# The first transfers of a weight-streaming kernel: whole slabs and a whole x instead of halves

## The chip, the cores and the metric

One Trainium2 chip. The kernel is one program that runs on 8 cores at once, each with its own tokens and its own copy of the inputs. The metric is the device time in microseconds of the slowest core.

## What is computed

The reference is one layer of a hybrid trunk for 512 prompt tokens and 32 sample tokens of width 1024, in float32:

```
xn = rmsnorm(x) * g
z  = xn @ W_in                       # 1024 x 7168: u, v, B, C, h, gate_A, gate_B
u, v = gelu(u), layernorm(gelu(v));  a = u * (tril(W_s) v + b_s)
bconv = B * causal_conv3(C * h)
m  = sigmoid(gate_A) * (a @ W_pA) + sigmoid(gate_B) * (bconv @ W_pB)
x  = x + m @ W_o
x  = x + (silu(y @ W_gate) * (y @ W_up)) @ W_down      # y = rmsnorm(x), inner width 2816
return rmsnorm(x), new conv rows, new v rows
```

## The kernel before

Each core owns 72 tokens (and takes in up to 56 more that its mixing needs), and so few tokens make the weights the load: every core streams all weight matrices once. The host cuts them into 73 slabs (`ORDER`), each 128 partitions x 2048 float32, 1 MB, in the order in which they are used. In memory a slab's rows lie 9216 bytes apart (`PITCH`), of which 8192 are data.

A slab goes through four hands.

- SP (L323 to L345) issues its DMA into one of six buffers of `w_raw` (`RAW = 6`). From slab 6 on, SP first waits (L338) until DVE has made the low part of the slab that used the buffer before. All transfers of slabs and of x stand in SP's one queue, in program order.
- ACT (`high_piece`, L571) casts it into `w_hi` (L578), one of four ring slots.
- DVE (`low_piece`, L730) subtracts that from the raw slab into `w_lo` (L733), which also frees the raw buffer.
- PE (`products`, L354) multiplies: per 128 rows three matmuls, high x high (L369), low x high (L370) and high x low (L374).

ACT and DVE work in pieces: `pieces(n)` is 4 for slabs 0 and 1 and for the last three, 2 for the others. Transfers are a separate number: `transfers(n)` (L163) is 2 for those same slabs, so that each half of 4 KB a row has its own semaphore and its own landing, and 1 for the others, whose rows are 8 KB. The very last slab comes in four transfers.

At the start the order is this. SP issues the first half of x (L330, 2 KB rows), the first half of slab 0, the second half of x, the second half of slab 0, then slab 1 in halves, then whole slabs. ACT waits for x's first half (L628), makes the first four tiles of `xg_hi` (L630, which loads a function table first), casts two pieces of slab 0, then the same for the second halves (L627 to L633), then slab 1, then slab 2. DVE follows it: four tiles of `xg_lo` (L786), two pieces, and again (L783 to L789). It then waits for PE to have turned x (L792) and takes its statistics (L793).

PE starts with `turn_tokens(0)` (L487): it waits for `ident_ready` (L494), the identity matrix that POOL makes with a memset and an affine select (L967, L969), and for x's first half, and transposes four tiles of x. Then come the first four row blocks of the first column block, `turn_tokens(1)` for the second half of x, and the rest. POOL then loads the small inputs and later spreads three rows over the partitions (L991 to L997).

The last wait of a slab's issue, in code:

```
before = n - RAW
if i < transfers(before):
    sp.wait_ge(raw_loaded[slot][i], 16 * loads_to(before, i))
sp.wait_ge(lo_ready, pieces_to(before - 1) + (i + 1) * pieces(before) // transfers(n))
```

Of the kernel before, what the change touches and what calls it, by code (L numbers as in the profile page):

```python
# [16 lines left out]
P = 128  # L17
# [11 lines left out]
KD = D // P  # L29
W = 512  # L30
KS = 4
# [108 lines left out]
FIRST_FINE, LAST_FINE = 2, SLABS - 3  # L140


def pieces(n):
    return 4 if n < FIRST_FINE or n >= LAST_FINE else 2


def pieces_to(n):

    return sum(pieces(s) for s in range(n + 1))


def piece_at(n, piece):
    size = SLAB // pieces(n)
    return slice(piece * size, (piece + 1) * size)
# [7 lines left out]

def transfers(n):  # L163

    return 2 if n < FIRST_FINE or n >= LAST_FINE else 1


def loads_to(n, i):

    return sum(transfers(s) > i for s in range(n % RAW, n + 1, RAW))  # L170
# [15 lines left out]
def trunk_kernel(nc, slabs, x_t, cols, ws_t, bs_rows, ln_g, ln_b, norm_final, y_out, conv_out, v_out):  # L186
    ctx = ExitStack()
    with ctx:
        def sb(name, shape, dt=F32):
            return ctx.enter_context(nc.sbuf_tensor(name, shape, dt))  # L190
# [5 lines left out]
        xt = sb("xt", [P, KD, P])  # L196
# [58 lines left out]
        def sem(name):  # L255
            return ctx.enter_context(nc.semaphore(name))

        raw_loaded = [[sem(f"raw_loaded{n}_{i}") for i in range(2)] for n in range(RAW)]
        last_loaded = [sem(f"last_loaded{i}") for i in range(2)]
        xt_loaded = [sem(f"xt_loaded{i}") for i in range(2)]  # L260
        cols_loaded = sem("cols_loaded")
        x_turned, x_kept = sem("x_turned"), sem("x_kept")
        ws_loaded, bs_loaded, gf_loaded = sem("ws_loaded"), sem("bs_loaded"), sem("gf_loaded")
# [48 lines left out]
        def half(n):  # L312
            return slice(n * W, (n + 1) * W)
# [9 lines left out]
        @block.sync  # L323
        def _(sp):
            for n in range(SLABS):
                slot = n % RAW
                for i in range(2):
                    if n == 0:

                        sp.dma_start(xt[:, i * KS:(i + 1) * KS, :].rearrange("p k n -> p (k n)"), x_t[i]).then_inc(xt_loaded[i], 16)  # L330
                    if i >= transfers(n):
                        continue
                    if n >= RAW:
# [5 lines that stand above are left out]
                    at, size, loaded = i * SLAB // 2, SLAB // transfers(n), raw_loaded[slot][i]  # L339
                    if n < SLABS - 1:  # L340
                        sp.dma_start(w_raw[:, slot, at:at + size], slabs[n][:, at:at + size]).then_inc(loaded, 16)  # L341
                    else:

                        sp.dma_start(w_raw[:, slot, at:at + W], slabs[n][:, at:at + W]).then_inc(last_loaded[i], 16)
                        sp.dma_start(w_raw[:, slot, at + W:at + 2 * W], slabs[n][:, at + W:at + 2 * W]).then_inc(loaded, 16)  # L345
            sp.wait_ge(y_made, 1)
            sp.dma_start(y_out[:, half(1)], y[:, half(1)]).then_inc(y_stored, 16)
            sp.wait_ge(v_stored, 16)
            sp.wait_ge(conv_stored, 32)
            sp.wait_ge(y_stored, 32)  # L350

        @block.tensor
        def _(pe):
# [28 lines left out]
            def down(n):  # L382
                size = SLAB // pieces(n)
                for piece in range(pieces(n)):
                    tiles = [(k, *final(part), c) for k, part, c in units(n) if c // size == piece]
                    pe.wait_ge(hi_ready, pieces_to(n - 1) + piece + 1)
                    for k, _, out, c in tiles:
                        at = slice(c, c + out.shape[1])
                        pe.matmul(out, h_hi[:, k], w_hi[:, n % RING, at], start=False, stop=False)  # L389
                        pe.matmul(out, h_lo[:, k], w_hi[:, n % RING, at], start=False, stop=False)  # L390
                    pe.wait_ge(lo_ready, pieces_to(n - 1) + piece + 1)
                    for k, _, out, c in tiles:
                        at = slice(c, c + out.shape[1])
                        done = pe.matmul(out, h_hi[:, k], w_lo[:, n % RING, at], start=False, stop=k == KF - 1)  # L394
                    if (piece + 1) * size % (SLAB // 2) == 0:
                        done.then_inc(half_used if (n, piece) != (SLABS - 1, pieces(n) - 1) else acc_done, 1)
# [89 lines left out]

            def turn_tokens(n):  # L487

                pe.wait_ge(xt_loaded[n], 16)
                for j in range(KS):  # L490
                    last = pe.transpose(turn_ps[:, n, j * P:(j + 1) * P], xt[:, n * KS + j, :], ident[:])  # L491
                last.then_inc(x_turned, 1)

            pe.wait_ge(ident_ready, 1)  # L494
            turn_tokens(0)
            for name in IN_ORDER:
                between = (lambda: turn_tokens(1)) if name == IN_ORDER[0] else None
                whole(name, in_slab(name), xg_hi, xg_lo, rows_of.get(name[:-1], OWN), between)
                if name in behind:
                    behind[name]()  # L500
# [67 lines left out]
        def _(act):  # L568
            made = [0]

            def high_piece(s, piece):  # L571
                at = piece_at(s, piece)
                if s == SLABS - 1 and piece % 2 == 0:
                    act.wait_ge(last_loaded[piece // 2], 16)
                else:
                    i = 2 * piece // pieces(s) if transfers(s) == 2 else 0
                    act.wait_ge(raw_loaded[s % RAW][i], 16 * loads_to(s, i))
                act.copy(w_hi[:, s % RING, at], w_raw[:, s % RAW, at]).then_inc(hi_ready, 1)  # L578
# [46 lines left out]
            act.dma_start(col[:], cols).then_inc(cols_loaded, 16)  # L625
            act.wait_ge(cols_loaded, 16)
            for n in range(2):  # L627
                act.wait_ge(xt_loaded[n], 16)  # L628
                for k in range(n * KS, (n + 1) * KS):
                    act.activation(xg_hi[:, k, :], xt[:, k, :], ACT.Copy,  # L630
                                   scale=col[:, NORM_MIX + k:NORM_MIX + k + 1]).then_inc(x_hi, 1)
                for piece in range(n * pieces(0) // 2, (n + 1) * pieces(0) // 2):
                    high_piece(0, piece)  # L633
# [470 lines left out]
```

## Time and profile before

| | |
|---|---|
| time, median of 3 runs | 250.0 us (248.98 to 251.04) |
| the profiled execution | 250.3 us, span 248.6 us on its slowest core, core 3 |
| spans of the eight cores | 245.5 to 248.6 us |
| TensorE clock granted, mean | 0.986 to 0.992 |
| PE busy, share of the span | 219.0 us, 88% |
| DVE busy | 209.8 us, 84% |
| ACT busy | 178.0 us, 72% |
| moved by DMA | 77.95 MB, 314 GB/s over the span |

The profile shows one execution on the slowest core. Its engines are all busy most of the time and the DMA queue nearly all of the time, so the shares alone name no bound; the waits and the landings, stretch by stretch, have to be read. Slabs are not named in the trace: they are counted by SP's issues of L341, in order.

### The profile page before, as it was taken

The page shows a single profiled execution, that of the slowest core. Times are in us where ns is not written, and L with a number is a line of the kernel's source. Part 1 is how long each engine was busy: PE and PEld are TensorE (multiplying, and loading weights), DVE is VectorE, ACT ScalarE, POOL GpSimd, SP SyncE. Part 2 cuts the span into 40 slices and gives each one's busy share as a digit, 9 for nine tenths or more (in the row PEclk, how much of TensorE's full clock was granted, in tenths as well). Part 3 has the DMA queues.
Part 4 walks back from the last instruction along what each step waited for, and adds up shares of the span by engine and source line. Part 5 has one row for each costly group of instructions (what it writes and reads, how often), then busy time and mean ns, then how long its engine had stood idle before and what let it go on. Part 6 is the DMA issues. An engine that isn't in the chain of part 4 may idle for free.

```text
span 248.6 us, 3043 instructions; the slowest of 8 cores (245.5 to 248.6 us)
## 1 busy us (share of the span) xinstructions
PE 219.0 (88%) x1058; PEld 143.5 (58%) x1058; DVE 209.8 (84%) x258; ACT 178.0 (72%) x228; POOL 13.9 (6%) x20
## 2 busy tenths in 40 slices
PE   0039999996999899999999988999999999999991
PEld 0037745553676466666665554566666669566990
DVE  0742989999899999989997999999898988869972
ACT  3660998795392698888674887976967775788852
POOL 0031409001010000000000000000000000000000
PEclk9999999998999999999999999999999999999999
DMA  5999999999999899999999999999999999999911
GB/s 141 265 355 306 351 337 341 339 347 322 322 324 349 285 290 310 331 349 339 341 341 352 348 332 347 336 347 339 340 328 316 341 347 347 340 343 324 339 44 47
DMA packets 12438, 77.95 MB, mean 314 GB/s; under 512 B 1708, under 2 KB 1708, under 8 KB 3720
## 3 DMA queue, kind: packets, MB, share of 16 engines
q1 hardware_dynamic: 11892, 77.22, 92.1%
q0 software_dynamic: 304, 0.36, 0.7%
q10 hardware_dynamic: 228, 0.18, 0.3%
q8 instruction: 8, 0.13, 0.2%
q14 instruction: 6, 0.05, 0.1%
HBM read 77.42 MB, written 0.34 MB: 313 GB/s over the span
## 4 chain that ended last, share of the span: by engine, by line
PE 48%; DVE 21%; DMA 21%; ACT 4%; issue 2%; SPq 2%; ACTq 0%
DMA w_raw<-in_slabs_dram 21%; DVE w_lo L733 15%; PE z L374 14%; PE z L369 13%; PE z L370 13%; ACT w_hi L578 2%; SPq L341 2%; PE acc L394 2%; PE acc L389 1%; PE acc L390 1%; PE z L390 1%; PE turn_ps L443 1%; PE z L394 1%; PE z L389 1%; DVE stats L764 1%
## 5 line engine op out<-in xcount | busy, mean ns | idle before, releaser
L733 DVE TENSOR_TENSOR w_lo<-w_raw,w_hi 128x1024 fp32r<-128x1024 f32 (+1 forms) x156 | 174.8, 1171 | 15.9 <-ACT w_hi L578 15.1
L578 ACT CAST w_hi<-w_raw 128x1024 fp32r<-128x1024 f32 (+1 forms) x156 | 145.7, 994 | 21.2 <-DMA w_raw<-in_slabs_dram 20.7
L369 PE MATMUL z<-w_hi,act_hi 128*72 128x512 f32 (+2 forms) x144 | 58.8, 408 | 0.8 <-ACT w_hi L578 0.4
L370 PE MATMUL z<-w_hi,act_lo 128*72 128x512 f32 (+2 forms) x144 | 58.0, 403 | 0.0
L374 PE MATMUL z<-w_lo,act_hi 128*72 128x512 f32 (+2 forms) x144 | 47.5, 407 | 4.7 <-DVE w_lo L733 4.5
L369 PE MATMUL z<-w_hi,a_hi 128*72 128x512 f32 (+1 forms) x112 | 42.0, 380 | 0.0
L370 PE MATMUL z<-w_hi,a_lo 128*72 128x512 f32 (+1 forms) x112 | 41.7, 377 | 0.0
L374 PE MATMUL z<-w_lo,a_hi 128*72 128x512 f32 (+1 forms) x112 | 32.7, 379 | 1.7 <-DVE w_lo L733 1.7
L374 PEld LDWEIGHTS z<-w_lo,act_hi 128*72 128x72 f32 (+2 forms) x144 | 21.4, 153 | 19.7 <-DVE w_lo L733 8.5
L369 PEld LDWEIGHTS z<-w_hi,act_hi 128*72 128x72 f32 (+2 forms) x144 | 22.1, 153 | 13.4 <-ACT w_hi L578 1.3
L370 PEld LDWEIGHTS z<-w_hi,act_lo 128*72 128x72 f32 (+2 forms) x144 | 22.0, 153 | 11.2 <-issue 0.4
L374 PEld LDWEIGHTS z<-w_lo,a_hi 128*72 128x72 f32 x112 | 15.3, 141 | 11.3 <-DVE w_lo L733 3.4
L370 PEld LDWEIGHTS z<-w_hi,a_lo 128*72 128x72 f32 x112 | 15.9, 142 | 8.2
L369 PEld LDWEIGHTS z<-w_hi,a_hi 128*72 128x72 f32 x112 | 15.8, 141 | 8.2
L491 PE MATMUL turn_ps<-ident,xt 128*128 128x128 f32 x8 | 1.7, 353 | 16.5 <-POOL ident L969 16.5
L389 PE MATMUL acc<-w_hi,act_hi 128*72 128x512 f32 (+1 forms) x44 | 14.4, 344 | 0.3 <-ACT w_hi L578 0.3
L390 PE MATMUL acc<-w_hi,act_lo 128*72 128x512 f32 (+1 forms) x44 | 14.1, 337 | 0.0
L491 PEld LDWEIGHTS turn_ps<-ident,xt 128*128 128x128 f32 x8 | 1.2, 181 | 16.7 <-POOL ident L969 16.5
L394 PE MATMUL acc<-w_lo,act_hi 128*72 128x512 f32 (+1 forms) x44 | 10.6, 339 | 0.1
L611 ACT CAST act_hi<-turn_ps 128x288 fp32r<-128x288 f32 (+1 forms) x8 | 3.1, 383 | 9.4 <-PE turn_ps L443 9.4
L604 ACT ACT_TABLE_LOAD x3 | 3.8, 1283 | 6.1 <-DVE msq L769 6.1
L389 PEld LDWEIGHTS acc<-w_hi,act_hi 128*72 128x72 f32 x44 | 6.2, 141 | 2.7 <-ACT w_hi L578 0.8
(112 smaller groups left out, 142.2 us busy)
## 6 DMA issues: line engine op xcount, KB each, us to landing
w_raw<-in_slabs_dram SPq DMA_DIRECT2D x68, 1024.0 KB, 11.8
w_raw<-in_slabs_dram SPq DMA_DIRECT2D x8, 512.0 KB, 12.7
w_raw<-in_slabs_dram SPq DMA_DIRECT2D x4, 256.0 KB, 13.2
xt<-in_x_t_dram SPq DMA_DIRECT2D x2, 256.0 KB, 5.3
ws<-in_ws_t_dram POOLq DMA_DIRECT2D x1, 288.0 KB, 8.4
out_y_dram<-u SPq DMA_DIRECT2D x1, 144.0 KB
out_y_dram<-u ACTq DMA_DIRECT2D x1, 144.0 KB
col<-in_cols_dram ACTq DMA_DIRECT2D x1, 36.0 KB, 3.4
```

Of the source, the lines that this page charges most:

```text
L341: sp.dma_start(w_raw[:, slot, at:at + size], slabs[n][:, at:at + size]).then_inc(loaded, 16)
L369: pe.matmul(out, hi[:, k], w_hi[:, n % RING, c], start=k == first_k, stop=False)
L370: pe.matmul(out, lo[:, k], w_hi[:, n % RING, c], start=False, stop=False)
L374: done = pe.matmul(out, hi[:, k], w_lo[:, n % RING, c], start=False, stop=k == last_k)
L389: pe.matmul(out, h_hi[:, k], w_hi[:, n % RING, at], start=False, stop=False)
L390: pe.matmul(out, h_lo[:, k], w_hi[:, n % RING, at], start=False, stop=False)
L394: done = pe.matmul(out, h_hi[:, k], w_lo[:, n % RING, at], start=False, stop=k == KF - 1)
L491: last = pe.transpose(turn_ps[:, n, j * P:(j + 1) * P], xt[:, n * KS + j, :], ident[:])
L578: act.copy(w_hi[:, s % RING, at], w_raw[:, s % RAW, at]).then_inc(hi_ready, 1)
L604: act.activation(root[:], src, ACT.Sqrt, bias=eps[:, 0:1]).then_inc(root_ready, 1)
L611: act.copy(pair(t)[0], src).then_inc(split_hi, 1)
L733: dve.tensor_tensor(w_lo[:, s % RING, at], w_raw[:, s % RAW, at], fbits(w_hi[:, s % RING, at]), ALU.subtract).then_inc(lo_ready, 1)
```

## The change

`transfers(n)` no longer gives two transfers for the first two slabs, and x has one semaphore and one transfer, with the host laying it out so that each partition's row is one run of 4 KB. The pieces in which ACT and DVE work stay as they are.

```diff
 def transfers(n):
-    return 2 if n < FIRST_FINE or n >= LAST_FINE else 1
+    return 2 if n >= LAST_FINE else 1
...
-        xt_loaded = [sem(f"xt_loaded{i}") for i in range(2)]
+        xt_loaded = sem("xt_loaded")
...
                 slot = n % RAW
+                if n == 0:
+
+                    sp.dma_start(xt[:].rearrange("p k n -> p (k n)"), x_t).then_inc(xt_loaded, 16)
                 for i in range(2):
-                    if n == 0:
-
-                        sp.dma_start(xt[:, i * KS:(i + 1) * KS, :].rearrange("p k n -> p (k n)"), x_t[i]).then_inc(xt_loaded[i], 16)
                     if i >= transfers(n):
                         continue
...
             def turn_tokens(n):
 
-                pe.wait_ge(xt_loaded[n], 16)
+                pe.wait_ge(xt_loaded, 16)
...
             for n in range(2):
-                act.wait_ge(xt_loaded[n], 16)
+                act.wait_ge(xt_loaded, 16)
...
-            "x_t": rows.T.reshape(2, KS, P, P).transpose(0, 2, 1, 3).reshape(2, P, -1),
+            "x_t": rows.T.reshape(KD, P, P).transpose(1, 0, 2).reshape(P, -1),
```

## Rows read from the trace of the kernel before

**Rows 1.** The cores: span and mean granted clock

```profile
core 3: 248.6 us, clock 0.991
core 4: 245.5 us, clock 0.991
```

**Rows 2.** Windows, core 3: busy time by engine, PE clock, DMA share, GB/s

```profile
2.00:4.00 2.00, 0.00 (x0) 0.00 (x0) 0.00 (x0) 0.00 (x0) 0.00 (x0) 1.00 0.83 244
4.00:6.00 2.00, 0.00 (x0) 0.00 (x0) 0.10 (x1) 1.89 (x4) 0.00 (x0) 1.00 0.87 166
6.00:8.00 2.00, 0.00 (x0) 0.00 (x0) 1.06 (x4) 0.67 (x3) 0.00 (x0) 1.00 1.01 217
8.00:10.00 2.00, 0.00 (x0) 0.00 (x0) 1.31 (x3) 1.94 (x5) 0.00 (x0) 1.00 0.99 274
10.00:12.00 2.00, 0.00 (x0) 0.00 (x0) 1.88 (x6) 1.61 (x4) 0.00 (x0) 1.00 1.01 297
...
30.00:40.00 10.00, 9.46 (x40) 5.65 (x40) 8.55 (x7) 9.99 (x13) 2.60 (x2) 1.00 1.00 338
```

**Rows 3.** Waits, core 3, first 40 us: total, times, longest (us)

```profile
PE turn_ps L491 <- POOL ident L969: 16.5, 1, 16.5
...
POOL ident L969 <- issue: 15.2, 1, 15.2
POOL lng L991 <- issue: 9.6, 1, 9.6
```

**Rows 4.** Waits, first 20 us, core 0 (first line) and core 4

```profile
PE turn_ps L491 <- POOL ident L969: 14.5, 1, 14.5
...
PE turn_ps L491 <- POOL ident L969: 12.9, 1, 12.9
...
POOL ident L969 <- issue: 11.2, 1, 11.2
```

**Rows 5.** SP's issues up to slab 25, its landing: core 3; then core 0, core 4

```profile
L341 SPq DMA_DIRECT2D w_raw<-in_slabs_dram x28: 327/328/1352, 1.2 to 85.5; - x28
...
DMA to landing us min/median/max: 6.2/6.2/6.2
...
83.53 2.60 SPq L341 DMA_DIRECT2D w_raw<-in_slabs_dram  x2
...
80.79 5.24 SPq L341 DMA_DIRECT2D w_raw<-in_slabs_dram  x3
```

**Rows 6.** Line L578's idle time, core 3: at 29:60, then at 120:236

```profile
  DMA w_raw<-in_slabs_dram: 1.1, 1
...
  DMA w_raw<-in_slabs_dram: 14.5, 17
```

**Rows 7.** Issue to landing, core 3: slab 0's second half (issued 2.17); slab 7

```profile
DMA to landing us min/median/max: 8.3/8.3/8.3
...
DMA to landing us min/median/max: 18.5/18.5/18.5
```

**Rows 8.** Timeline, core 3: start, duration (us), engine, line, idle before

```profile
4.10 1.28 ACT L630 ACT_TABLE_LOAD   x1 [4.10 <-DMA xt<-in_x_t_dram]
5.40 1.28 ACT L630 ACTIVATE act_hi<-xt,col 128x128 fp32r<-128x128 f32 x4
...
12.58 2.40 ACT L578 CAST w_hi<-w_raw 128x512 fp32r<-128x512 f32 x4 [0.93 <-DMA w_raw<-in_slabs_dram]
...
13.23 2.56 DVE L733 TENSOR_TENSOR w_lo<-w_raw,w_hi 128x512 fp32r<-128x512 f32 x4 [0.78 <-ACT w_hi L578]
17.25 0.78 PE L369 MATMUL z<-w_hi,act_hi 128*128 128x512 f32 x1
22.98 0.70 DVE L793 BATCH_NORM_STATS2 stats<-turn_ps 128x6 f32<-128x512 f32 x1 [7.20 <-PE turn_ps L491]
```

**Rows 9.** Windows, core 3, near the end: same columns

```profile
228.00:230.00 2.00, 2.00 (x19) 2.00 (x18) 2.00 (x2) 1.69 (x4) 0.00 (x0) 1.00 0.96 309
230.00:232.00 2.00, 2.00 (x19) 2.00 (x18) 2.00 (x4) 1.94 (x3) 0.00 (x0) 1.00 0.95 340
```

## The prediction

> **What bounds the kernel now.** I read the page's span first, then the cores, then what each engine waits for at the start, and last the landings in three stretches. The profiled execution has a span of 248.6 us on its slowest core, core 3; its device time was 250.3 us, so 1.7 us lie around the span. The other cores end up to 3.1 us sooner: core 4 needs 245.5 [rows 1]. They run the same program on the same slab sizes, so whatever sets core 3 back sets the time.
>
> At the start the transfers crawl. Between 2 and 12 us they move 244, 166, 217, 274 and 297 GB/s in stretches of 2 us, together 2 us x 1198 GB/s = 2.4 MB, where 338 GB/s is what 8 KB rows reach at 30 to 40 us [rows 2]. This is the stretch that the change touches. But PE does not work yet: its first instruction, the turning of x, waits until 16.5 us for the identity matrix. POOL writes that matrix with an affine select (L969), and POOL itself has been idle for 15.2 us before it, waiting for nothing that the profile shows [rows 3]. The same view has a second wait of this kind, 9.6 us before the first partition broadcast (L991).
>
> Does that start decide the end? Follow slab 25, the 28th issue of L341 on SP, at 85.5 us on core 3: 69.0 us after PE's start. It waits for slab 19's buffer, so for DVE and whatever feeds it. Core 0 starts at 14.5 and issues it at 83.5, core 4 starts at 12.9 and issues it at 80.8 [rows 4, 5]: 69.0 and 67.9 us. Taken from the same two views, all eight cores lie between 67.9 and 69.3 us, though their starts lie 3.8 us apart. On core 3 the slab then lands 6.2 us after its issue [rows 5], where slab 7 took 18.5 [rows 7]: by then almost nothing is queued ahead of it. So up to about 85 us the slowest core is paced by computing, counted from the identity. ACT's casts between 29 and 60 us wait for a landing once, for 1.1 us; between 120 and 236 us they wait 17 times, 14.5 us together [rows 6]. From slab 25 on the transfers set the pace: 248.6 - 85.5 = 163.1 us on core 3, 245.5 - 80.8 = 164.7 on core 4. The end is therefore PE's start, which the identity sets, plus 69, plus 163 to 165 us.
>
> **What the change costs and brings, part by part.** *Bytes and issues.* The bytes stay. SP issues three DMAs fewer, so slab 2 and those behind it are issued some 3 x 0.33 = 1.0 us sooner (the median issue takes 328 ns [rows 5]). That gains nothing: they stand in a queue (slab 7 waited 18.5 us from issue to landing, of which its own 1 MB at 338 GB/s needs 3.1).
>
> *x.* Its first half lands at 4.1 us and ACT starts there [rows 8]. As one transfer it has 256 KB more ahead of its landing: 1.1 us at 244 GB/s, 1.6 at 166. So it lands at 5.2 to 5.7; I take 5.4 us, as the second rate falls in its stretch only towards the end. ACT's table load and first four activations (1.28 us each) then end at 8.0.
>
> *Slab 0.* The second half landed at 2.2 + 8.3 = 10.5 us [rows 7]. The whole slab has the same bytes ahead of it as that second half had, so it lands at 10.5 if the rate stays and sooner if it rises; I take the late value, the hostile one. Four pieces take ACT 2.4 us [rows 8]. So it casts two to 11.7, takes four activations to 13.0, casts two more to 14.2 and slab 1's four to 16.6. Before, it was done at 15.0. DVE follows, ending 0.8 us after it as now (13.23 + 2.56 against 12.58 + 2.40 [rows 8]): slab 1's low parts are done at 17.4 instead of 15.8.
>
> *What hides that.* On core 3 the first product starts at 17.25 [rows 8], and its high and low part would be there by 11.8: 5.4 us of cover. DVE's next work, the statistics of x at 22.98, waits for PE: 5.6 us of cover. Slab 2 comes next on ACT and is wanted only after PE has been through slabs 0 and 1. On core 4, whose PE starts at 12.9 and needs its first product some 0.8 later, 1.9 us remain. Slabs 6 and 7 wait for the low parts of slabs 0 and 1, so SP issues them some 2 us later, behind slabs that are still queued. So I cost the coarser landings at nothing; with the cover gone, each us late would move PE's start by one us.
>
> *The rate.* Nothing before shows 8 KB rows at the start, so I bound it. If the slow start is the rows' fault, 2.4 MB at 338 GB/s need 7.1 us instead of 10: the stream runs 2.9 us ahead. If it is the start itself, the nearest row is the kernel's last slabs, halves with the same 4 KB rows: 309 and 340 GB/s at 228 to 232 us [rows 9], mean 325, which makes 0.3 us of the same bytes. I take the low end: the same row size was nearly as fast there. A loss in rate has no row.
>
> [...]
>
> *What a lead is worth.* On core 3 nothing, whichever end holds: slab 25 is issued when DVE has slab 19 done, and that is 69 us after the identity. A lead of 2.9 us only empties the queue sooner. It may help cores that start sooner, such as core 4, and they are not the slowest.
>
> *The identity.* The change does not touch it; only its surroundings on the HBM change. The first wait is 11.2 us on core 4 and 15.2 on core 3 [rows 3, 4], the second 9.6, beside 8 KB rows at over 300 GB/s. Shortest and longest bound what other traffic could do: between about 5.6 us less and 4.0 us more. I take no change, as the stream's queue is full in both versions (DMA share near 1 from 6 us on [rows 2]).
>
> The Trainium skill (GPSIMD Engine Reference, Instruction dispatch) puts the first call of a freshly loaded GpSimd kernel at about 6 us with no instruction visible. Were it so, the identity would stand near 7 us and slab 0's landing would hold PE instead; the trace has 9.6 and 15.2, so this sum goes by the rows.
>
> The sum for core 3: 248.6 + 0 (issues) + 0 (coarser landings, hidden) + 0 (lead, absorbed) + 0 (identity) = 248.6, and 250.3 with what lies around; the median of the runs shown is 250.0, and on its scale the forecast is 250.0.
>
> **The rivals.** *B, the identity comes sooner.* If POOL's first wait falls to the second's 9.6 us, the identity stands at about 11 us and slab 0 starts PE near 12, as on core 4. For it: the first wait lies in the stretch of small rows, the second in one of large rows. Against it: they are different instructions, and the waits differ by 4.0 us among cores with identical rows. The slowest core then ends like core 4, 245.5 + 1.7 = 247.2 us.
>
> *C, slower: the identity comes later.* If POOL's wait and the transfers share something and the larger rows take more of it, the wait grows. For it: both are slow at the same time. Against it: the second wait is the shortest and has the fullest stream beside it. The price is one for one; it counts as slower from 2.5 us on, and the spread between cores, 4.0 us, gives 254.0.
>
> *D, the whole lead reaches the end.* For it: from 120 us on ACT waits for landings. Against it: 69 us on every core between identity and slab 25. It would give 250.0 - 2.9 = 247.1 us.
>
> **How the numbers follow.** The forecast has 0.62, B 0.19, D 0.06, C 0.13. One per cent, about what a measurement of this kernel can tell from no change, is 2.5 us. The forecast falls within it; B and D lie beyond it on the fast side, but a partial B would not, so: faster 0.23, same 0.64, slower 0.13. The range runs from 246.9, which takes in B and D, to 252.0, two us of a later identity; about 0.13 is left out above and little below. The forecast alone is 249.0 to 251.2.
>
> **What would show it.** In the profile of the changed kernel: x landing near 5.4 us and slab 0 near 10.5 or sooner; POOL's first wait still 11 to 15 us; PE's first wait ended by the identity and not by a landing; slab 25 issued 68 to 69 us after it. The rate between 6 and 12 us tells the two ends of its bound apart. The forecast is wrong if the identity moves by over 2.5 us on the slowest core, or if slab 25 keeps less than 67 us from it, which would mean that landings paced the first 85 us after all.

## The result and the profile after

| | before | after |
|---|---|---|
| median of 17 runs each | 250.0 us | 251.96 us (250.79 to 254.06) |
| ratio of the times | | 1.0073, 95% interval 1.0053 to 1.0094 |
| profiled execution, device time | 250.3 us | 251.13 us |
| its span, slowest core | 248.6 us, core 3 | 249.4 us, core 4 |

The change makes the kernel 0.7% slower. That is less than one per cent, but the interval excludes no change, and the forecast had neither the sign nor the reason. Medians are of all runs, but a ratio leaves out those in which a die ran at a lower granted clock, so it need not be the quotient of the medians. Below, lines of the changed kernel count one higher than before: L970 is the affine select that was L969.

The cores of the changed kernel, span and mean granted clock, against [rows 1]:

```profile
core 0: 246.2 us, clock 0.989
core 1: 248.4 us, clock 0.988
core 2: 249.0 us, clock 0.987
core 3: 246.1 us, clock 0.994
core 4: 249.4 us, clock 1.000
core 5: 245.0 us, clock 0.989
core 6: 246.8 us, clock 0.987
core 7: 246.2 us, clock 0.990
```

There are two groups now: cores 1, 2 and 4 with 248.4 to 249.4 us, and five with 245.0 to 246.8. The clock does not divide them; core 4 has the highest. Their first waits do. Waits of core 4 in the first 40 us (total, times, longest), against [rows 3]:

```profile
PE turn_ps L492 <- POOL ident L970: 17.8, 1, 17.8
...
POOL ident L970 <- issue: 13.6, 1, 13.6
POOL lng L992 <- issue: 9.6, 1, 9.6
...
DVE stats L794 <- PE turn_ps L492: 6.9, 1, 6.9
ACT L631 <- DMA xt<-in_x_t_dram: 6.0, 1, 6.0
```

PE still starts when the identity is there, but the sum of POOL's part no longer works out. Before, on core 3, POOL sat still for 15.2 us and PE began at 16.5. Now POOL sits still for 13.6 us, less than then, and PE begins at 17.8. The missing time lies in the select itself. The timeline of core 4 from 10 us (start, duration, engine, line, operation; idle before in brackets), against [rows 8]:

```profile
11.01 1.14 ACT L579 CAST w_hi<-w_raw 128x512 fp32r<-128x512 f32 x2 [2.39 <-DMA w_raw<-in_slabs_dram]
11.66 1.29 DVE L734 TENSOR_TENSOR w_lo<-w_raw,w_hi 128x512 fp32r<-128x512 f32 x2 [2.65 <-ACT w_hi L579]
12.05 1.27 ACT L631 ACTIVATE act_hi<-xt,col 128x128 fp32r<-128x128 f32 x4
12.87 1.13 DVE L787 SCALAR_TENSOR_TENSOR act_lo<-xt,col,act_hi 128x128 fp32r<-128x128 f32 x4
13.23 3.20 ACT L579 CAST w_hi<-w_raw 128x512 fp32r<-128x512 f32 x6
13.92 3.69 DVE L734 TENSOR_TENSOR w_lo<-w_raw,w_hi 128x512 fp32r<-128x512 f32 x6
14.60 3.17 POOL L970 TENSOR_SCALAR_AFFINE_SELECT ident<-ident 128x128 f32<-128x128 f32 x1 [13.61 <-issue]
...
17.82 0.90 PE L492 MATMUL turn_ps<-ident,xt 128*128 128x128 f32 x3 [17.82 <-POOL ident L970]
```

The select lasts 3.17 us; before, the same instruction took 0.28 us on core 3 and at most 0.73 on any of the eight. It ends at 17.77. DVE's six low parts run without a gap from 13.92 to 17.61, and 0.16 us after the last of them the select is done. On core 1 DVE ends at 17.42 and the select at 17.57, on core 2 at 17.49 and 17.64. PE starts at 17.6 to 17.8 us on these three cores, at 13.8 to 15.4 on the other five (mean 14.8); their spans differ by the same 2.9 us (mean 248.9 against 246.1).

Core 5, the fastest, in the same views:

```profile
10.38 1.13 DVE L787 SCALAR_TENSOR_TENSOR act_lo<-xt,col,act_hi 128x128 fp32r<-128x128 f32 x4
11.43 3.87 DVE L734 TENSOR_TENSOR w_lo<-w_raw,w_hi 128x512 fp32r<-128x512 f32 x6
...
14.34 0.42 POOL L970 TENSOR_SCALAR_AFFINE_SELECT ident<-ident 128x128 f32<-128x128 f32 x1 [13.34 <-issue]
```

Its x landed at 4.9 us, that of core 4 at 6.0; DVE began the same six 2.5 us sooner and was nearly through when POOL came. Its six take 3.87 us instead of 3.69: there is a hole of under 0.1 us before slab 1's first, and one instruction is 0.1 us longer while the select goes by.

The transfers, in windows of core 4 (busy time by engine, PE clock, DMA share, GB/s), against [rows 2]:

```profile
2.00:4.00 2.00, 0.00 (x0) 0.00 (x0) 0.00 (x0) 0.00 (x0) 0.00 (x0) 1.00 0.70 200
4.00:6.00 2.00, 0.00 (x0) 0.00 (x0) 0.00 (x0) 0.00 (x0) 0.00 (x0) 1.00 1.01 257
6.00:8.00 2.00, 0.00 (x0) 0.00 (x0) 0.15 (x1) 1.94 (x4) 0.00 (x0) 1.00 0.96 233
8.00:10.00 2.00, 0.00 (x0) 0.00 (x0) 1.01 (x4) 0.62 (x3) 0.00 (x0) 1.00 0.96 266
10.00:12.00 2.00, 0.00 (x0) 0.00 (x0) 0.34 (x1) 0.99 (x2) 0.00 (x0) 1.00 0.96 307
```

They sum to 2 us x 1263 GB/s = 2.53 MB where it was 2.40: 0.4 us of lead at 324 GB/s, the rate of this core at 30 to 40 us. The start crawls nearly as before. (That sets one core after beside another before; over all eight cores slab 5 lands at 27.6 us in the mean, where it was 28.1.) Further on, SP's issue of slab 25:

```profile
85.64 2.60 SPq L342 DMA_DIRECT2D w_raw<-in_slabs_dram  x2
```

That is 67.8 us after PE's start; before it was 69.0 and 67.9 [rows 4, 5]. ACT's casts wait for landings 16.8 us, 21 times, between 120 and 236 us, where it was 14.5 and 17 [rows 6].

### The profile page after: what moved, and what is told of

Same layout as the page of the kernel before. It is cut to its first block, busy times and chain, and to the rows that moved or that the text cites. A ratio compares the mean times of both kernels' runs of the same rounds, so it can differ in the third digit from the quotient of the medians.

```text
span 249.4 us, 3040 instructions; the slowest of 8 cores (245.0 to 249.4 us)
## 1 busy us (share of the span) xinstructions
PE 217.9 (87%) x1058; PEld 142.6 (57%) x1058; DVE 209.5 (84%) x258; ACT 177.4 (71%) x228; POOL 16.9 (7%) x20
## 4 chain that ended last, share of the span: by engine, by line
PE 42%; DVE 29%; DMA 12%; issue 8%; ACT 5%; POOL 1%; ACTq 0%; POOLq 0%; SPq 0%
DVE w_lo L734 21%; DMA w_raw<-in_slabs_dram 12%; PE z L375 11%; PE z L370 11%; PE z L371 11%; ACT w_hi L579 2%; PE acc L395 2%; POOL ident L970 1%; PE acc L390 1%; PE acc L391 1%; PE z L391 1%; PE z L395 1%; PE z L390 1%; DVE stats L765 1%; PE turn_ps L444 1%
## 5 line engine op out<-in xcount | busy, mean ns | idle before, releaser
L734 DVE TENSOR_TENSOR w_lo<-w_raw,w_hi 128x1024 fp32r<-128x1024 f32 (+1 forms) x156 | 174.9, 1171 | 15.8 <-ACT w_hi L579 15.0
L375 PE MATMUL z<-w_lo,act_hi 128*72 128x512 f32 (+2 forms) x144 | 47.0, 403 | 4.9 <-DVE w_lo L734 4.7
L370 PEld LDWEIGHTS z<-w_hi,a_hi 128*72 128x72 f32 x112 | 15.8, 141 | 8.2
L492 PE MATMUL turn_ps<-ident,xt 128*128 128x128 f32 x8 | 1.8, 358 | 17.8 <-POOL ident L970 17.8
L492 PEld LDWEIGHTS turn_ps<-ident,xt 128*128 128x128 f32 x8 | 1.3, 194 | 18.1 <-POOL ident L970 17.8
L395 PE MATMUL acc<-w_lo,act_hi 128*72 128x512 f32 (+1 forms) x44 | 10.6, 340 | 0.1
L787 DVE SCALAR_TENSOR_TENSOR act_lo<-xt,col,act_hi 128x128 fp32r<-128x128 f32 x8 | 2.3, 348 | 7.9 <-ACT act_hi L631 7.9
## 6 DMA issues: line engine op xcount, KB each, us to landing
w_raw<-in_slabs_dram SPq DMA_DIRECT2D x70, 1024.0 KB, 12.3
w_raw<-in_slabs_dram SPq DMA_DIRECT2D x4, 512.0 KB, 14.5
w_raw<-in_slabs_dram SPq DMA_DIRECT2D x4, 256.0 KB, 12.3
```

The lines of the kernel that those rows point to most:

```text
L370: pe.matmul(out, hi[:, k], w_hi[:, n % RING, c], start=k == first_k, stop=False)
L375: done = pe.matmul(out, hi[:, k], w_lo[:, n % RING, c], start=False, stop=k == last_k)
L734: dve.tensor_tensor(w_lo[:, s % RING, at], w_raw[:, s % RAW, at], fbits(w_hi[:, s % RING, at]), ALU.subtract).then_inc(lo_ready, 1)
```

## The experiments

They ran on three other chips, on which the kernel before takes 253.9 to 254.2 us, so each ratio is to the kernel before on the same chip. "PE starts" are those of the eight cores in one profiled execution.

**Which part of the change?** x whole, the slabs in halves:

```diff
-    return 2 if n >= LAST_FINE else 1
+    return 2 if n < FIRST_FINE or n >= LAST_FINE else 1
```

> One part alone: x comes whole with 4 KB rows, slabs 0 and 1 stay in halves. Theory T (larger rows beside POOL's first wait lengthen the wait and the affine select, so that PE starts later on the slowest core): x is a fifth of the early bytes, so little of the 1.9 us shows: 250.0 to 250.7 us, latest PE start at 16 to 17 us. Rival R (the later landing delays ACT and DVE, and that reaches the end): x lands 1 to 2 us later and ACT starts as much later, so most of the loss is here: 251 to 252 us with PE's start unchanged.

Measured: 254.09 us, ratio 0.9997 (0.9970 to 1.0024). PE starts 14.7 to 16.2 us, the select 0.74 us at most.

The kernel before with `transfers` of the changed one, so slabs 0 and 1 whole and x in halves:

> The other part alone: slabs 0 and 1 come whole with 8 KB rows, x in halves. T: most of the loss is here: 251.0 to 252.0 us, latest PE start at 17 to 18 us. R: the high and low parts of slab 0's first half come 2.5 us later, hidden behind PE's start: 250.0 to 250.5 us, PE start unchanged.

Measured: 254.00 us, ratio 0.9994 (0.9969 to 1.0018). PE starts 13.5 to 15.6 us, the select 0.80 us at most. Neither part alone shows a cost, and in neither is a select held; the two intervals reach 1.0024 and 1.0018, so by the times alone a small part of the loss could still be in one of them.

The kernel before with slabs 0 to 5 in halves:

```diff
-    return 2 if n < FIRST_FINE or n >= LAST_FINE else 1
+    return 2 if n < RAW or n >= LAST_FINE else 1
```

> The opposite of the change: slabs 0 to 5, all that is issued without a wait, come in halves with 4 KB rows, x in halves as before. T: no 8 KB row runs beside POOL's first wait, so it is shorter or the same: latest PE start at 15 to 16.5 us, 249.0 to 250.0 us. R: the landings of slabs 0 and 1 are those of before: 250.0 us, PE start as before.

Measured: 255.10 us, ratio 1.0038 (1.0011 to 1.0065), with PE starts of 13.1 to 15.45 us. So four further slabs in halves cost 1 us (the mean core's span rises by 0.84 us, over 12 runs), with no late identity. If that is the transfers' rate, it is some 0.2 us per MB, and 2.5 MB made whole bring half a us; this is an estimate, as the rate itself was not told apart from the extra issues and waits.

**Is the slow start the rows, POOL, or neither?** The changed kernel, with SP holding back every slab until the identity is there:

```diff
+                    sp.wait_ge(ident_ready, 1)
```

> The changed kernel, but SP issues no slab before POOL has the identity; x and the small columns alone move before that. T: POOL's first wait is stretched by the transfers; without them it falls well below the 11 to 15 us seen so far, to 9 us or less on every core, and PE's first wait ends there. If the wait is POOL's own (rival S), it stays at 12 to 15 us. The slabs start late by design, so the time rises in both cases by about the time that SP waits, and only the wait is read.

Measured: 263.02 us, one execution. POOL's timeline and the windows of core 0:

```profile
10.50 0.28 POOL L971 TENSOR_SCALAR_AFFINE_SELECT ident<-ident 128x128 f32<-128x128 f32 x1 [9.50 <-issue]
```

```profile
12.00:14.00 2.00, 0.00 (x0) 0.00 (x0) 0.00 (x0) 0.00 (x0) 1.73 (x4) 1.00 0.79 262
14.00:16.00 2.00, 0.00 (x0) 0.00 (x0) 0.00 (x0) 0.00 (x0) 0.00 (x0) 1.00 1.10 350
16.00:18.00 2.00, 0.99 (x2) 0.77 (x3) 1.01 (x2) 1.67 (x5) 0.00 (x0) 1.00 0.86 201
18.00:20.00 2.00, 2.00 (x6) 1.60 (x6) 2.00 (x7) 1.68 (x5) 0.00 (x0) 1.00 1.13 269
20.00:22.00 2.00, 2.00 (x6) 1.52 (x6) 0.53 (x1) 0.00 (x0) 0.91 (x2) 1.00 0.90 254
```

With only x under way POOL is still for 9.5 us on core 0 and its select takes 0.28 us on all eight cores. The select starts at 10.6 us in the mean over the cores, against 14.2 in the profile before, and 14.0 to 14.8 in those of the three kernels above, which ran on the same chip. So in this kernel the traffic lengthens POOL's wait, by some 3.5 us. And the stream starts slowly with 8 KB rows too, and after POOL's first wait is over: 201 to 269 GB/s in four of its first five stretches.

**Does the loss come back?** The changed kernel once more, on one of these chips:

> The changed kernel itself, timed beside the kernel before on the chip of the other runs of this call. Theory T (POOL's first wait and affine select last longer beside the larger rows, PE starts later on the slowest core): 1.0 to 2.0 us over the kernel before, latest PE start 17 to 18 us. Rival N: either part alone moved nothing (254.1 and 254.0 against 254.0), so both together move nothing on such a chip: within 0.5 us of the kernel before, PE start as in it.

Measured: 254.84 us, ratio 1.0032 (1.0013 to 1.0050). Cores 2 and 4 have selects of 3.12 and 2.08 us, PE starts at 18.4 and 18.6 and the longest spans, 252.7 and 251.8 us. Over 12 runs of it and 35 of the kernel before, the slowest core of a run averages 253.2 against 252.4 us, but the fastest 248.8 against 249.3: the change pulls the cores apart.

And one profiled execution of the kernel before:

> The kernel before, for its profile on the chip of this call. Theory T2 (the end is the later of two: PE's start plus some 235 us, and the stream of transfers): PE's starts lie at 13 to 16.5 us, the affine select takes under 1 us on every core.

Measured: 254.97 us; PE starts 13.4 to 15.7 us, the select 0.59 us at most.

**What is a later or an earlier identity worth?** The kernel before, with POOL filling three tiles before it reports the identity:

```diff
-                               pattern=[[-1, P]], channel_multiplier=1).then_inc(ident_ready, 1)
+                               pattern=[[-1, P]], channel_multiplier=1).then_inc(zero_set, 1)
+            pool.wait_ge(zero_set, 2)
+            pool.memset(lng[:], 0.0).then_inc(zero_set, 1)
+            pool.wait_ge(zero_set, 3)
+            pool.memset(lnb[:], 0.0).then_inc(zero_set, 1)
+            pool.wait_ge(zero_set, 4)
+            pool.memset(gf[:], 0.0).then_inc(ident_ready, 1)
```

> The kernel before, but POOL fills three tiles of 128 x 1024 between the affine select and telling that the identity is there, some 3 us by the 0.2 us that its 128 x 128 fill took. T (the end is PE's start plus a fixed 230 to 235 us): the time rises by 2.5 to 3.5 us. Rival U (the stream of transfers sets the end from the start, PE's start has slack): it rises by 1 us or less.

Measured: 255.48 us, ratio 1.0064 (1.0035 to 1.0092). On core 1 the select ends at 14.55 us and the last fill at 17.57, so the identity is 3.0 us late; PE starts at 15.8 to 18.5 us. The time rises by 1.4 us (1.6 by the ratio): a later identity costs, but here only about half of what it is late.

The identity read from memory over ACT's queue, which also sends POOL on to its inputs at once; on the kernel before, then on the changed one:

```diff
+            act.dma_start(ident[:], eye).then_inc(eye_loaded, 16)
-            pe.wait_ge(ident_ready, 1)
+            pe.wait_ge(eye_loaded, 16)
```

> The kernel before, but the identity comes from memory in a DMA of 64 KB behind the columns on ACT's queue, so POOL's first wait is off PE's path (POOL's load then comes with the mixing weights' affine select). PE's first wait ends at 4 to 6 us and the first product starts near 8.7 us, when slab 0's first half has its low part, instead of 15 to 17. T: the time falls until the stream alone holds it: 3 to 5 us less than the kernel before. U: 1 us less or none.

> The changed kernel with the identity from memory. The first product then waits for slab 0's landing, near 11.8 us, 3 us later than in eye_before. T: the change costs nothing any more, since PE starts early in both and the stream holds the end: within 1 us of eye_before, 3 to 5 us less than the kernel before. Rival V (the coarser landing itself costs, not POOL): 1.5 to 3 us more than eye_before.

Measured: 255.06 us, ratio 1.0022 (0.9998 to 1.0047), with PE starts of 7.5 to 9.3; and 253.54 us, ratio 0.9979 (0.9957 to 1.0001), with PE starts of 11.2 to 12.6. The gain of 3 to 5 us that was expected of an earlier PE start did not come. As POOL's 288 KB now came into the first transfers as well, the edit was made cleaner: POOL's work as it was, its identity unused, PE's own first in SP's queue.

```diff
+            sp.dma_start(eye[:], eye_in).then_inc(eye_loaded, 16)
-            pe.wait_ge(ident_ready, 1)
+            pe.wait_ge(eye_loaded, 16)
```

> The kernel before with the identity from memory, now first in SP's queue; POOL does all it did, its own identity goes unused, so its inputs come no sooner. PE's first wait ends at 4 to 5.5 us, the first product follows slab 0's first half near 9 us. T2: what stays is the stream: 1 to 3 us less than the kernel before where PE's start held the slowest core. Rival U (the stream alone holds the end): within 0.5 us.

> The changed kernel with the same identity from memory. T2: the change's loss went through PE's wait for POOL, so none of it is left: within 0.5 us of eye2_before. Rival V (the coarser landings or the larger rows cost by themselves): 0.8 to 2 us more than eye2_before, as without the identity from memory.

Measured: 254.51 us, ratio 1.0024 (0.9997 to 1.0050), and 253.87 us, ratio 0.9994 (0.9970 to 1.0018). In the profile of the kernel before on the same chip (before_look), core 3 starts PE at 14.7 us and issues slab 25 at 83.25. In the first of these two kernels, its PE timeline and SP's issue of slab 25:

```profile
4.64 1.09 PE L493 MATMUL turn_ps<-eye,xt 128*128 128x128 f32 x4 [4.64 <-DMA xt<-in_x_t_dram]
...
81.98 5.23 SPq L343 DMA_DIRECT2D w_raw<-in_slabs_dram  x3
```

PE starts 10 us sooner, slab 25 is issued 1.3 us sooner, and the end gains nothing: the gap is 77 us instead of 69, so something other than PE's start holds that stretch there; the landings are the candidate. ACT's casts on this core wait for landings for 15.8 us between 16 and 83 us, where they wait 7.5 in the kernel before on this chip; that speaks for it, but no run tried it. With the identity out of POOL's hands the change costs nothing: by the ratios the second kernel is 0.3% faster than the first, though their intervals overlap.

**Is it the depth of SP's queue?** The changed kernel, where SP issues slab 2 only when slab 0 has landed:

```diff
+                if n == 2:
+                    sp.wait_ge(raw_loaded[0][0], 16)
```

> The changed kernel, but SP issues slab 2 only when slab 0 has landed, near 9 to 11 us, with slab 1 still on its way. Theory Q (POOL's wait and select are stretched by how much is queued at once; the change queues its bytes some 1.4 us sooner and in longer rows): POOL is done sooner, latest PE start at 15 to 16.5 us, time within 0.5 us of the kernel before or less. Rival W (only the row size counts): as the changed kernel, 0.8 to 1.9 us over the kernel before, latest PE start 17.5 to 18.5.

Measured: 254.56 us, ratio 1.0027 (1.0005 to 1.0050). Selects of 3.08, 3.74, 3.92 and 3.37 us on cores 0, 3, 5 and 7, the ones where x landed at 6.8 to 7.5 us; 0.60 at most on the others. So not the queue; late x and long select go together in this profile (why, stands under the cause).

**Transfers, or DVE's run of low parts?** The timelines above suggested that the select waits for DVE. The changed kernel, with one wait ahead of slab 1's first low part:

```diff
+                if s == 1 and piece == 0:
+                    dve.wait_ge(ident_ready, 1)
```

> The changed kernel, but DVE waits for the identity once, before slab 1's first low part. In the traces so far every late select ends 0.15 us after DVE ends an unbroken run of low parts (core 4 of the changed kernel: DVE's six from 13.92 to 17.61, select 14.60 to 17.77). Theory H: DVE's run holds POOL's select. Then the select is let go after slab 0's last low part: it lasts at most 1.3 us on all cores, PE starts at 16.8 us or sooner on all of them, DVE's last low part ends by about 18.5 us and is wanted later than that, and the time is that of the kernel before: ratio 0.997 to 1.002, and 0.5 to 1 us under the changed kernel's in the same call. Rival W: the whole transfers slow the select by themselves. Then it still lasts 2 to 4 us on three or four cores, and the ratio stays at 1.003. The Trainium skill (SBUF, Who interferes with whom) says that a DVE instruction with two inputs in SBUF contends with a GpSimd instruction that reads SBUF; the low part has two such inputs and the select reads the identity's tile, so that rule speaks for H.

Measured: 253.81 us, ratio 0.9994 (0.9965 to 1.0024). Core 2, DVE and then POOL:

```profile
12.95 1.13 DVE L789 SCALAR_TENSOR_TENSOR act_lo<-xt,col,act_hi 128x128 fp32r<-128x128 f32 x4
14.00 1.29 DVE L736 TENSOR_TENSOR w_lo<-w_raw,w_hi 128x512 fp32r<-128x512 f32 x2
15.65 2.50 DVE L736 TENSOR_TENSOR w_lo<-w_raw,w_hi 128x512 fp32r<-128x512 f32 x4 [0.37 <-POOL ident L972]
...
15.34 0.28 POOL L972 TENSOR_SCALAR_AFFINE_SELECT ident<-ident 128x128 f32<-128x128 f32 x1 [14.34 <-issue]
```

The select takes 0.28 us in the hole that the wait makes, where six without it would have run over it to 17.7. On all eight cores it lasts 0.94 us at most, and PE starts at 14.2 to 15.7 us. The transfers are those of the changed kernel.

The changed kernel beside it:

> The changed kernel as it is, on the chip and beside the runs of the other two. Theory H and rival W alike: the select lasts 1.5 to 4 us on two to four cores, and on no other but those where DVE's low parts run without a gap over it; ratio 1.003 to 1.007.

Measured: 254.39 us, ratio 1.0025 (0.9998 to 1.0051). Cores 3 and 4 have selects of 3.88 and 3.55 us and PE starts at 17.8 and 18.1; the others at most 1.14. The intervals of the two overlap, so it is the timelines that tell them apart, and the times agree with them.

The kernel before, halves everywhere, with seven of the eight low parts made twice:

```diff
+        spare = sb("spare", [P, 7, 512], mybir.dt.bfloat16)
+                if s < FIRST_FINE and s + piece > 0:
+                    dve.tensor_tensor(spare[:, 4 * s + piece - 1, :], w_raw[:, s % RAW, at], fbits(w_hi[:, s % RING, at]),
+                                      ALU.subtract)
```

> The kernel before, its transfers untouched (halves everywhere), but DVE makes seven of the eight low parts of slabs 0 and 1 twice, the first time into a tile that nobody reads: 7 more instructions of some 0.6 us, so that its run has no gap from about 9 to 19 us. Theory H: the select, wherever it comes in that stretch, is held until the run ends: it lasts 2 to 7 us on all or nearly all cores, PE starts between 18 and 20 us on all of them instead of 13 to 16.5, and the time rises by 1 to 3 us (three runs' worth of POOL's delay gave 1.5 us for 3.3 us): ratio 1.004 to 1.012. Rival W: the transfers are those of before, so the select lasts 0.8 us at most and PE starts where it did; DVE's later low parts (last at about 19 us) may cost the first products some 1 to 2 us at most.

Measured: 254.57 us, ratio 1.0016 (0.9996 to 1.0037). Core 3:

```profile
10.89 1.13 DVE L790 SCALAR_TENSOR_TENSOR act_lo<-xt,col,act_hi 128x128 fp32r<-128x128 f32 x4
11.94 0.68 DVE L735 TENSOR_TENSOR spare<-w_raw,w_hi 128x512 bf16<-128x512 f32 x1
12.54 0.68 DVE L737 TENSOR_TENSOR w_lo<-w_raw,w_hi 128x512 fp32r<-128x512 f32 x1
...
17.96 0.68 DVE L735 TENSOR_TENSOR spare<-w_raw,w_hi 128x512 bf16<-128x512 f32 x1
18.56 0.68 DVE L737 TENSOR_TENSOR w_lo<-w_raw,w_hi 128x512 fp32r<-128x512 f32 x1
...
12.47 6.92 POOL L973 TENSOR_SCALAR_AFFINE_SELECT ident<-ident 128x128 f32<-128x128 f32 x1 [11.48 <-issue]
```

The longest hold of all runs, 6.92 us, with the transfers of before: DVE ends at 19.24, the select at 19.39, PE starts at 19.45, and core 3 has the longest span, 252.8 us. So the transfers' shape is not needed. But the expectation of seven or eight such cores missed: this is the only one. On core 5 the run was as long, with a hole in it:

```profile
13.21 0.69 DVE L737 TENSOR_TENSOR w_lo<-w_raw,w_hi 128x512 fp32r<-128x512 f32 x1
14.00 0.69 DVE L735 TENSOR_TENSOR spare<-w_raw,w_hi 128x512 bf16<-128x512 f32 x1
14.61 0.68 DVE L737 TENSOR_TENSOR w_lo<-w_raw,w_hi 128x512 fp32r<-128x512 f32 x1
15.21 0.78 DVE L735 TENSOR_TENSOR spare<-w_raw,w_hi 128x512 bf16<-128x512 f32 x1
...
14.85 0.59 POOL L973 TENSOR_SCALAR_AFFINE_SELECT ident<-ident 128x128 f32<-128x128 f32 x1 [13.86 <-issue]
```

Low parts follow each other every 0.60 us; here 14.00 comes 0.79 after 13.21, a hole of 0.19 us while DVE waits for a cast of slab 1. The select comes after that hole, waits for the one instruction under way (to 15.29) and is done at 15.44, and the next instruction is 0.10 us longer. Read over all the kernels here in which POOL's identity starts PE, this holds without exception: a select is kept for longer than the one DVE instruction that it meets only where DVE has had no hole since x's low parts, and then to the end of that run or its next hole. A select that came sooner, before the last of x's low parts, was not kept though the run had no hole so far (core 7 of after_again, 13.43 to 13.73 us). The shortest hole that let it by is 0.03 us (core 2 of this kernel).

## Why the prediction failed where it did

**The cause.** DVE's low parts hold POOL's affine select. In both kernels DVE makes two low parts of slab 0, then those of x's second half, two more of slab 0 and the four of slab 1; up to slab 1's first it needs 3.5 us (11.66 to 15.12 us on core 4). Whether there is a hole then goes by how far slab 1 lands behind slab 0. In the four profiles with x and slabs whole and DVE's waits unchanged (after, after_again, after_third, paced) the two landings are 2.65 to 3.39 us apart on 14 cores, and none of these has a hole; on the other 18 they are 3.51 us or more apart, and each has one ahead of slab 1's first low part, of 0.02 us or more. On cores 1, 2 and 4 of the profile after slab 0 lands late, at 10.8 to 11.0 us, and slab 1 only 2.9 to 3.2 behind it, so the run lies on the select. With x in halves its second half stands between the two slabs in the queue, and they land 4.4 to 5.4 us apart (slabs_only); with slabs in halves their first halves land 3.9 to 5.7 us apart (x_only); all 16 cores have a hole of 0.4 us or more. A late x alone does not decide: core 1 of after_third has x at 7.1 us and a select of 0.70 us, core 3 of the profile after has x at 4.3 and no hole. That a run holds the select is shown from both sides, by yields on all eight cores and by twice on one; the account of which landing leaves the hole is read from the timelines and not tried by itself.

The Trainium skill (SBUF — State Buffer, Who interferes with whom) says that a DVE instruction with two inputs in SBUF contends with a GpSimd instruction that reads SBUF, as the port pair that the two engines share is an exclusive lock. The low part has two such inputs (`w_raw`, `w_hi`) and the select reads `ident`. The traces agree that the two stop each other: where a hole stood ahead of the select it ends 0.15 us behind the one instruction that it met, and where none did the hold went over one to twelve.

**The identity: "The change does not touch it … I take no change."** This is the step that failed: the term that the sum puts at 0 for the identity. POOL's wait did stay (12.3 to 14.6 us on the eight cores after, within the 11.2 to 15.2 of [rows 3, 4]). But I bounded only the wait and took the select behind it as a constant, with no row for its duration. It went from 0.28 us to 2.05 to 3.17 on three cores. Rival C was right that the identity comes later, and wrong in where: not in the wait, and not through anything that it shares with the transfers, although the wait does lengthen beside them (quiet). Neither sign that was named for being wrong came: the latest identity moved by 1.3 us, not 2.5, and slab 25 kept 67.8 us from it.

**What hides the coarser landings: half right.** The shift was sized well: I had DVE's last low part at 17.4 us, and on the three late cores it ends at 17.42, 17.49 and 17.61. In part that is luck: the sum was made for core 3, where it ended at 15.23, sooner than before. I then looked for who needs its result, found 5.4 us of cover, and costed it at nothing. I did not ask who needs what DVE occupies meanwhile. The one instruction that stands ahead of PE's start was in that very stretch. Ending 0.15 us after 17.4, it starts PE at 17.6, 1.1 us later than core 3 before, out of numbers that I had.

**x and slab 0: near.** x, forecast for 5.4 us, lands at 4.3 to 4.9 on cores 0, 3, 5 and 6 and at 6.0 to 7.3 on 1, 2, 4 and 7. The mean is right and hides what matters: the late ones are the cores where the select was held longest (1, 2, 4: 2.05 to 3.17 us; 7: 1.32), and of the early ones only core 3 comes near (0.94). Slab 0, forecast for 10.5, lands at 8.5 to 9.1 us on the early four and at 10.2 to 11.0 on the late ones.

**The rate: right at the low end.** 0.4 us of lead by 12 us, of bounds of 0.3 to 2.9. The slow start is not the rows' (quiet). For the most bandwidth the Trainium skill (DMA: Bandwidth & Descriptors, Rules for kernel authors) asks for 128 partitions and at least 1 MiB per DMA, by which whole slabs should gain over halves. The rule's direction agrees with fine6 and with slab 5, which lands half a us sooner; the profile's loss lies elsewhere.

**"End = PE's start + 69 + 163": half right.** Between cores it holds, with 67.7 to 69.3 us to slab 25 on all cores of eleven profiles in which POOL sets the start (in a twelfth, fine6, 67.8 to 70.9; quiet, whose slabs start late by design, has 76 to 82); and in the profile after, the late cores' 2.9 us reach the end whole. But as a law of what a shift is worth it failed twice: late3 passed on about half, and in eye2_before 10 us at the start bought nothing. A constant gap between cores does not say that it will stay constant when the start moves: a second limit lies within a few us of the first. That it is the landings is argued, not shown, but the trace before hinted at it. I read ACT's waits from 29 to 60 us on core 3 alone, one wait of 1.1 us; on core 4, whose PE starts at 12.9, the same view has (total, times, longest)

```profile
ACT w_hi L578 <- DMA w_raw<-in_slabs_dram: 6.6, 8, 1.9
```

So rival B's 247.2 us was not to be had either, in the runs that tried it, and D's lead, if the 0.3% between the two eye2 kernels is that, shows only with the identity out of the way.

**The size.** In the profile PE's latest start moved from 16.5 to 17.8 us, +1.3, and the slowest span from 248.6 to 249.4, +0.8, with the remaining 0.5 us given back behind PE's start. The medians differ by 2.0 us. Over the 17 runs of the changed kernel the slowest core averages 250.2 us and the fastest 245.7; the one execution before whose spans are known has 248.6 and 245.5, which points to the slow end here too. One profile each does not say how often and how long the select is held in the other runs; that part is open. So is why the loss is 0.7% on the chip of the result and 0.3% on the others; there the stream is slower (164.6 to 168.0 us from slab 25 to the end for the changed kernel, against 162.2 to 164.2 on the first chip), which would hide more of a late start, but this was only argued. No kernel here is clearly faster than the one before: the lowest, eye_after, has an interval that reaches 1.0001.

## What to carry to other kernels

When work is moved in time, ask not only who waits for its result but which instruction of another engine it will now lie beside: one engine can hold up another's instruction with no semaphore between them, as DVE did POOL's here, and the view shows it as a longer instruction, not as a wait. Compare the duration of the same instruction on every core; one that goes from 0.28 to 3 us and ends 0.15 us after its neighbour's run points to its cause, which a wait put in by hand can then test. And try the parts of a change together as well as singly, and a shift in both directions, before taking a fixed distance between two events for a law.

## What the chip showed that was not expected

- A run of DVE instructions without a hole kept POOL's select for up to 6.92 us, and a hole of 0.03 us, even one before the select came, was enough to let it in at the next boundary. Why x's low parts must stand in the run unbroken was not tried.
- POOL's first wait, waiting for nothing that the profile shows, is 9 to 10 us with x alone under way and 11 to 15 us beside the slabs (quiet; the profiles before and after). In the two eye2 kernels, beside the slabs too, it is 9.1 to 12.9 us; why was not tried.
- Of each pair of cores (0 and 1, 2 and 3, 4 and 5, 6 and 7) one got its whole x 1.1 to 2.4 us later than the other in the profile after.
- The stream starts below the 324 to 338 GB/s of 30 to 40 us whatever the rows: 166 to 297 GB/s from 2 to 12 us with 4 KB rows (core 3 before), 200 to 307 with 8 KB rows (core 4 after), and 201 to 269 in four of five stretches with 8 KB rows started at 10.8 us (core 0 of quiet).
